# One Winograd block more in the first MLP product, its sums partly in PSUM, and one row operand on GpSimd

### What does this kernel compute?

```
D_MODEL = 1024; D_FF = 4 * D_MODEL; DEPTH = 2
h2 = rms_norm(x, w_norm2)
ff = jnp.square(jax.nn.relu(jnp.einsum('bsd,df->bsf', h2, w_ff1)))
x = x + jnp.einsum('bsf,fd->bsd', ff, w_ff2)
```

### What was edited?

Four things change together, in both layers.

- `CB` goes from 3 to 2: block 2 is a Winograd block now. The second whole block takes over the form by depth that the third had.
- The order of the seven products is P1, P5, P6, P2, P7, P3, P4, and some are summed in PSUM: P6 and then P7 go onto the banks of P1, P4 onto those too, and P3 onto those of P5. ScalarE copies P1, P1+P6 and P5 out in between (`copy_product`, three copies a block where there was one), VectorE makes three sums where it made seven, and ScalarE reads the fourth result (C21) straight from PSUM.
- The third row operand is summed by GpSimd (`third_sums`), six operations on 128 x 1152 elements.
- Weight slots are fixed per product (seven of the eight), and the order of work on ScalarE and VectorE around the blocks, the placing of the row operands of blocks 0 and 1 above all, is rewritten.

The diff, cut to its core:

```diff
-U_KVG, U_U, U_CONV, U_Q, U_OUT, U_FF, U_END = 0, 8, 12, 24, 32, 48, 60
+U_KVG, U_U, U_CONV, U_Q, U_OUT, U_FF, U_END = 0, 8, 12, 24, 32, 48, 56
-CB = 3
+CB = 2
-FORD = ("P1", "P2", "P5", "P6", "P7", "P4", "P3")
+FORD = ("P1", "P5", "P6", "P2", "P7", "P3", "P4")
-FACC = {"C11": 1, "U2": 2, "U3": 3, "C22": 4, "U4": 5, "C21": 6, "C12": 7}
+FACC = {"C11": 1, "C22": 2, "C12": 3}
+FCOPY = {"P1": 1, "P5": 2, "P6": 3}
...
+        def first_bank(b, kind):
+
+            if kind == "P2":
+                return 4
+            if kind in ("P5", "P3"):
+                return 0
+            return 2 if (FB - 1 - b) % 2 == 0 else 6
...
+            def third_sums():
+
+                pool.wait_ge(*norm_lo.at((2, TS, 1)))
+                pool.wait_ge(x_saved, 16 * T * (now["l"] + 1))
+                for pair in range(2):
+                    out = s_full[2][:, 2 * pair:2 * pair + 2, :]
+                    done = 4 * now["l"] + 2 * pair
+                    nc.gpsimd.tensor_tensor(out, s_part_rows(0, 0, 0, pair), s_part_rows(1, 0, 0, pair),
+                                            ALU.subtract).then_inc(s_part, 1)
+                    pool.wait_ge(s_part, done + 1)
+                    nc.gpsimd.tensor_tensor(out, out, s_part_rows(0, 0, 1, pair), ALU.add).then_inc(s_part, 1)
+                    pool.wait_ge(s_part, done + 2)
+                    nc.gpsimd.tensor_tensor(out, out, s_part_rows(1, 0, 1, pair), ALU.subtract).then_inc(s_third, 1)
...
+            def copy_product(b, kind, chunk, half):
+
+                if kind == "P1":
+                    rows_kept(2 * b)
+                act.wait_ge(f_used, fop(b, FORD.index(kind)))
+                nc.scalar.activation(quarter(b, chunk, half), product_banks(b, kind), ACT.Copy).then_inc(f_copy, 1)
...
                 if name == "C11":
-                    dve.wait_ge(t1_set, fblock(b) + 1)
+                    dve.wait_ge(f_copy, copied(b, "P1"))
                     dve.wait_ge(f_used, fop(b, FORD.index("P2")))
-                    ins = V.tensor_tensor(quarter(b, 0, 0), product_banks("P2"), quarter(b, 1, 0), ALU.add)
-                elif name == "U2":
...
+                    ins = V.tensor_tensor(quarter(b, 0, 0), product_banks(b, "P2"), quarter(b, 0, 0), ALU.add)
+                elif name == "C22":
+                    dve.wait_ge(f_copy, copied(b, "P5"))
                     dve.wait_ge(f_used, fop(b, FORD.index("P7")))
...
+                    ins = V.tensor_tensor(quarter(b, 1, 1), product_banks(b, "P7"), quarter(b, 1, 1), ALU.add)
+                else:
+                    dve.wait_ge(f_copy, copied(b, "P6"))
                     dve.wait_ge(f_used, fop(b, FORD.index("P3")))
...
+                    ins = V.tensor_tensor(quarter(b, 1, 0), product_banks(b, "P3"), quarter(b, 1, 0), ALU.add)
...
+                if kind in ("P6", "P7", "P3"):
+                    pe.wait_ge(f_copy, copied(b, {"P6": "P1", "P7": "P6", "P3": "P5"}[kind]))
                 if kind == "P4":
-                    pe.wait_ge(f_acc, acc_count(b, "C11"))
-                if kind == "P3":
-                    pe.wait_ge(f_acc, acc_count(b, "U2"))
+                    pe.wait_ge(f_acc, acc_count(b, "C22"))
...
-                ff1(1)
-                ff1_by_depth(2)
+                ff1_by_depth(1)
```

More of the change, by code:

```diff
@@ L409, in acc_count, with copied @@
             return len(FACC) * fblock(b) + FACC[name]
+        def copied(b, kind):
+            return len(FCOPY) * fblock(b) + FCOPY[kind]
         def row_number(b, k):
@@ L427, in program, with s_part_rows, product_banks @@
         s_full = tuple(view[:, 1] for view in (s1_full, s2_full, s3_full)) + (b_all[:, 1, 0:4, HR:ROWS],)
+        def s_part_rows(half, depth, part, pair):
+            k = 4 * depth + 2 * pair
+            return h_all[:, part, k:k + 2, half * HR:(half + 1) * HR].bitcast(F32)
         def quarter(b, chunk, half):
             return q[:, (2 * b + chunk) % 4, half * HR:(half + 1) * HR].rearrange("p (g n) -> p g n", g=2)
-        def product_banks(kind):
-            return ps[:, FBANK[kind]:FBANK[kind] + 2, 0:HG]
+        def first_bank(b, kind):
[4 more added lines that the diff above has]
+            return 2 if (FB - 1 - b) % 2 == 0 else 6
+        def product_banks(b, kind):
+            return ps[:, first_bank(b, kind):first_bank(b, kind) + 2, 0:HG]
         def ring_landed(n):
@@ L870, in _ @@
                 powers()
+                third_sums()
                 if l == DEPTH - 1:
@@ L1020, in f_high @@
                 i = FORD.index(kind)
[L1021 to L1025, removed]
+                if b > CB:
+                    act.wait_ge(f_used, fop(b - 1, i))
+                elif i < 4:
+                    act.wait_ge(*released(ids_of_w1(0) + i))
                 else:
-                    act.wait_ge(f_used, now["l"] * FOPS + m - 7)
+                    act.wait_ge(*released(ids_of_w1(1) + (0, 2, 1)[i - 4]))
                 if kind in FSUM:
@@ L1031, in f_high @@
                     act.wait_ge(f_in[FRAW[kind]], 16 * (fblock(b) + 1))
-                nc.scalar.activation(wh[:, fslot(b, i), :], raw[:, FRAW[kind], :], ACT.Copy).then_inc(f_hi, 1)
+                nc.scalar.activation(wh[:, i, :], raw[:, FRAW[kind], :], ACT.Copy).then_inc(f_hi, 1)
             def s_high(which, pair):
-                act.wait_ge(s_raw, now["l"] * 8 + 2 * which + pair + 1)
+                if which == 2:
+                    act.wait_ge(s_third, now["l"] * 2 + pair + 1)
+                else:
+                    act.wait_ge(s_raw, now["l"] * 6 + {0: 0, 1: 2, 3: 4}[which] + pair + 1)
                 pieces = slice(2 * pair, 2 * pair + 2)
@@ L1039, in s_high @@
                                      ACT.Copy).then_inc(s_hi, 1)
[L1041 to L1045, removed]
-            def relu_quarter(b, name, chunk, half):
-                n = ("C11", "C22", "C21", "C12").index(name)
-                act.wait_ge(f_acc, acc_count(b, name))
-                nc.scalar.activation(quarter(b, chunk, half), quarter(b, chunk, half), ACT.Relu).then_inc(f_relu, 1)
+            def copy_product(b, kind, chunk, half):
[3 more added lines that the diff above has]
+                nc.scalar.activation(quarter(b, chunk, half), product_banks(b, kind), ACT.Copy).then_inc(f_copy, 1)
+            def relu_quarter(b, name, chunk, half):
+                n = ("C11", "C22", "C12", "C21").index(name)
+                if name == "C21":
+                    act.wait_ge(f_used, fop(b, FORD.index("P4")))
+                    nc.scalar.activation(quarter(b, chunk, half), product_banks(b, "P4"), ACT.Relu).then_inc(f_relu, 1)
+                else:
+                    act.wait_ge(f_acc, acc_count(b, name))
+                    nc.scalar.activation(quarter(b, chunk, half), quarter(b, chunk, half), ACT.Relu).then_inc(f_relu, 1)
                 act.wait_ge(f_relu, 4 * fblock(b) + n + 1)
@@ L1304, in _ @@
                         s_high(which, pair)
-                relu_sq(1)
-                split(range(ids_of_w1(2), ids_of_w1(2) + 4))
+                    if which == 0:
+                        relu_sq(1)
+                f_high(CB, "P1")
+                f_high(CB, "P5")
+                f_high(CB, "P6")
+                f_high(CB, "P2")
                 rows_high(0, range(4))
                 last_high(0)
[L1310 to L1325, removed]
+                for pair in range(2):
+                    s_high(2, pair)
+                rows_kept(2)
+                for c in (2, 3):
@@ L1326, in _ @@
                     for g in range(GROUPS):
                         relu_part(c, g)
[L1328 to L1335, removed]
-                        f_high(b, "P4")
-                        f_high(b, "P3")
-                    else:
[L1339 to L1344, removed]
-                    relu_quarter(b, "C11", 0, 0)
[L1346 to L1351, removed]
-                        f_high(b + 1, "P7")
-                        f_high(b + 1, "P6")
+                copy_product(CB, "P1", 0, 0)
@@ new lines, in _ @@
+                f_high(CB, "P7")
+                f_high(CB, "P3")
+                f_high(CB, "P4")
+                for g in range(GROUPS):
+                    square_part(2, g)
+                copy_product(CB, "P5", 1, 1)
+                s_high(3, 0)
+                for g in range(GROUPS):
+                    square_part(3, g)
+                copy_product(CB, "P6", 1, 0)
+                s_high(3, 1)
+                rows_high(CB - 1, (0, 1, 2))
+                relu_quarter(CB, "C11", 0, 0)
@@ new lines, in _ @@
+                f_high(CB + 1, "P1")
+                last_high(CB - 1)
+                f_high(CB + 1, "P5")
+                relu_quarter(CB, "C22", 1, 1)
+                f_high(CB + 1, "P6")
+                rows_high(CB - 1, (3,))
+                f_high(CB + 1, "P2")
+                for b in range(CB + 1, FB):
+                    more = b + 1 < FB
+                    if b == CB + 1:
+                        copy_product(b, "P1", 0, 0)
```

(195 more changed lines are left out.)

53 lines of the change are left out of this document (12 added, 41 removed).

### What did one profiled run look like?

The page is one execution under the profiler, slowest core; times in us unless marked ns, Lnnn a source line. Parts: engine busy times, 40 slices in busy tenths (PEclk is TensorE's granted clock), DMA queues, the critical chain, the costliest instruction groups (busy, mean ns, idle before and its releaser), DMA issues.

```text
span 2182.3 us, 34116 instructions
## 1 busy us (share of the span) xinstructions
PE 2155.8 (99%) x13154; PEld 1931.8 (89%) x13154; DVE 1546.5 (71%) x2593; ACT 936.9 (43%) x1951; POOL 114.5 (5%) x207
## 2 busy tenths in 40 slices
PE   7999999999999999999999999999999999999998
PEld 6898788999999988888889987889999998888886
DVE  6424767888787787786863358578877787867768
ACT  5213833455555523323342158144655555223233
POOL 3300001000000000000122000010000000000002
PEclk9999999999999999999999999999999999999999
DMA  5210013344545786636312201223464549846363
GB/s 170 61 52 24 21 49 112 126 173 181 211 175 198 292 303 239 225 122 231 99 45 66 55 11 29 70 105 137 165 216 170 209 177 347 302 170 238 134 226 116
DMA packets 218001, 330.35 MB, mean 151 GB/s; under 512 B 14172, under 2 KB 104576, under 8 KB 217840
## 3 DMA queue, kind: packets, MB, share of 16 engines
q1 hardware_dynamic: 215776, 325.60, 42.1%
q0 software_dynamic: 2064, 2.57, 0.4%
HBM read 212.28 MB, written 115.64 MB: 150 GB/s over the span
## 4 chain that ended last, share of the span: by engine, by line
PE 95%; DVE 2%; DMA 1%; issue 1%; ACT 1%; POOL 0%; SPq 0%; DVEq 0%; ACTq 0%; POOLq 0%
PE ps L2169 30%; PE ps L2171 30%; PE ps L2170 30%; PE ps L2213 1%; PE ps L2322 1%; PE ps L2342 1%; DMA ff_ops<-row_op 1%; PE ps L2263 0%; PE ps L2275 0%; DMA x<-in_x_prompt 0%; PE ps L2299 0%; PE ps L2296 0%; DVE b_all L1586 0%; DVE xn L1434 0%; ACT q L953 0%
## 5 line engine op out<-in xcount | busy, mean ns | idle before, releaser
L2169 PE MATMUL ps<-h_all,w_hi 128*128 128x288 f32 (+1 forms) x1504 | 471.3, 313 | 1.5 <-DVE q L1720 1.2
L2171 PE MATMUL ps<-h_all,w_lo 128*128 128x288 f32 (+1 forms) x1504 | 470.1, 313 | 0.0
L2170 PE MATMUL ps<-h_all,w_hi 128*128 128x288 f32 (+1 forms) x1504 | 469.5, 312 | 0.0
L2169 PEld LDWEIGHTS ps<-h_all,w_hi 128*128 128x128 f32 x1504 | 282.2, 188 | 3.7 <-issue 1.8
L2170 PEld LDWEIGHTS ps<-h_all,w_hi 128*128 128x128 f32 x1504 | 282.2, 188 | 0.1
L2171 PEld LDWEIGHTS ps<-h_all,w_lo 128*128 128x128 f32 x1504 | 282.2, 188 | 0.0
L2169 PE MATMUL ps<-w_hi,h_all 128*128 128x512 f32 x576 | 232.0, 403 | 3.1 <-issue 2.9
L2171 PE MATMUL ps<-w_hi,h_all 128*128 128x512 f32 x576 | 225.6, 392 | 0.0
L2170 PE MATMUL ps<-w_lo,h_all 128*128 128x512 f32 x576 | 225.3, 391 | 0.0
L2169 PE MATMUL ps<-w_hi,ring_all 128*128 128x512 f32 x544 | 211.6, 389 | 0.0
L2170 PE MATMUL ps<-w_lo,ring_all 128*128 128x512 f32 x544 | 211.6, 389 | 0.0
(11 more groups left out here) (246 smaller groups left out, 4089.5 us busy)
## 6 DMA issues: line engine op xcount, KB each, us to landing
ff_ops<-row_op SPq DMA_DIRECT2D x128, 512.0 KB, 3.3
w_raw<-in_w_ff SPq DMA_DIRECT2D x128, 256.0 KB, 3.7
ring_all<-ff_ops SPq DMA_DIRECT2D x32, 1024.0 KB, 8.2
ring<-ff_ops SPq DMA_DIRECT2D x32, 1024.0 KB, 8.5
ff_raw<-q SPq DMA_DIRECT2D x96, 256.0 KB, 3.3
b_all<-in_w_ff SPq DMA_DIRECT2D x24, 1024.0 KB, 12.2
w_raw<-in_w_in SPq DMA_DIRECT2D x60, 256.0 KB, 3.3
ring<-ff_raw SPq DMA_DIRECT2D x12, 1024.0 KB, 5.6
```

What stands on the lines that cost most here:

```text
L2169: pe.matmul(out, sh, mh, start=first, stop=False)
L2170: pe.matmul(out, sh, ml, start=False, stop=False)
L2171: return pe.matmul(out, sl, mh, start=False, stop=last)
```

### How fast was the old version?

| | before |
|---|---|
| time, median of 3 runs | 2181.82 us (2181.06 to 2183.05) |
| profiled execution, its own time | 2184.08 us |
| its span | 2182.3 us |
| TensorE matmul busy | 2155.8 us (99%), 13154 instructions |
| VectorE busy | 1546.5 us (71%) |
| ScalarE busy | 936.9 us (43%) |
| GpSimd busy | 114.5 us (5%) |
| chain that ended last | TensorE 95%, VectorE 2%, DMA 1%, issue 1%, ScalarE 1% |

### What happened to the run time?

The kernel now needs 1.8% more time.

| | before | after |
|---|---|---|
| time, median | 2181.88 us (4 runs) | 2221.72 us (4 runs, 2220.68 to 2222.7) |
| ratio | | 1.0179, 95% interval 1.0167 to 1.0191 |
| span of the profiled execution | 2182.3 us | 2220.5 us |
| TensorE matmuls | 13154 | 13202 |
| VectorE busy | 1546.5 us | 1500.7 us |

The account below looks back on a forecast made before the run. TensorE was taken to bound the kernel, busy for all 42 us of the steady Winograd stretch. Matmul savings, removed waits and new entry waits gave 2181.8 - 5.5 - 1.2 + 1.0 = about 2176.1 us, range 2172.8 to 2182.5.

Parts of the forecast that it names:

- the one on GpSimd: Third row operand: six sums of 1.35 us leave VectorE, take GpSimd 12 to 18 us, needed after more than 30.
- The matmuls save 5.5 us, by 0.172 and 0.132 us each: One block per layer changes form, 24.7 us whole against 22.1 us Winograd: about 5.5 us less over two layers.
- Two waits for a sum of products, 1.2 us in all, go: VectorE's dropped sums of products take away two TensorE waits on such a sum, 1.2 us in all.
- The ScalarE copies between products that share a bank fit beside the product in between: Before products reuse a bank, ScalarE's copy of 0.65 to 0.75 us has another product of about 3.1 us beside it.
- VectorE gets slack from four sums fewer: In Winograd blocks VectorE loses four sums a block, 4 x 0.75 = 3.0 us, off the path, giving only slack.
- 0.5 us of waits at each entry: Entry to the Winograd blocks: TensorE waits 0.5 us each time, 1.0 us in the sum.
- The slower way that I named: VectorE or GpSimd late at both entries, TensorE standing 6 us a layer: 2188 us; slower had chance 0.11.

### Why was the prediction wrong?

The change was forecast at 2176.1 us (2172.8 to 2182.5), 5.7 us faster, and measured 2221.72 us, 39.8 us slower. The step that failed is the one on GpSimd: moving the sums of the third row operand to it was priced by whether GpSimd is done in time, and not by what it does to VectorE meanwhile.

**The main cause.** GpSimd's six sums of the third row operand in each layer, 128 x 1152 elements each, run beside VectorE's sums, and one holds up the other, just while VectorE makes the operands that everything at the entry to the Winograd blocks waits for. VectorE's operations of 1.35 us took 3.65 to 3.83 us beside them, and VectorE lost about 14.6 us a layer. TensorE then stood for 10.5 us in each layer, and worked at half clock after it. With the six sums replaced by two fills, so that the operand is not computed, the changed kernel took 2196.31 us, 13.0 us above before and not 39.8: 26.8 us are theirs (19 to 32 by the intervals). With the six sums on VectorE, as before, it took 2204.18 us, 20.9 above before, so moving them cost 18.9 us. Put alone into the kernel before, the same six sums made it 2206.11 us, 22.8 us slower.

The page "SBUF — State Buffer" of the Trainium skill, in its section "SBUF: two separate sides", says that VectorE and GpSimd share a port pair under an exclusive lock: whichever starts first has it for its whole instruction and the other fully blocks, and a VectorE operation with two inputs in this memory meets it only against a GpSimd operation that reads this memory. The trace agrees: about one operation of VectorE went through for each of GpSimd, and two fills of 2.07 us in all, which read nothing, left VectorE at 2.49 us for four operations.

**The second cause.** In the second Winograd block (block 3) VectorE's sums of products C11, C22 and C12 stand behind the weight parts of the next block, and these are late there, as the weights of block 4 are only loaded once the last part of block 3 is made (the load was issued at 473.9 us in the changed kernel, at 462.1 with the fills). TensorE stood 5.3 us a layer for C22, with a stretch at half clock. With the fills in place of GpSimd's sums, moving C11 and C22 ahead gave back 3.3 us, the wait having passed to C12; with C12 moved too the kernel took 2185.73 us, 3.1 above before. So 9.9 us are the order of these three sums (5 to 17 by the intervals).

Step by step:

- *The matmuls save 5.5 us, by 0.172 and 0.132 us each.* This held. Those two rates give 2 x 2.6 = 5.2 us; the 2.9 that the sum also took in, to come to 5.5, has no row behind it. The rate in the steady stretch is unchanged (304 matmuls in 40 us both times), the count rose by the 48 that the forms differ by, and with both losses cured TensorE was busy for 2.65 us less in the first layer (1073.48 us for 1076.13, at full clock both times). No run was quicker than before, though: with both losses cured 4.9 us of new waits and some 1.5 us of half clock ate the gain, and the spans were 2182.5 and 2182.3 us.
- *Two waits for a sum of products, 1.2 us in all, go.* They went, and 10.5 us came for C22. (They were set against 0.9 us of idling in one layer's window; one of the two, 0.6 us, lies in it.)
- *The ScalarE copies between products that share a bank fit beside the product in between.* They did: the changed kernel has no wait for a copy. Only when the waits for sums of products in block 3 were cured did 3.1 us for copies show.
- *VectorE gets slack from four sums fewer.* It did in the steady stretch, from 31.0 to 24.4 us busy in 600 to 640, and there it was worth nothing.
- *GpSimd's six sums take 12 to 18 us and have more than 30 us.* This is the step that failed. The duration came out a little above that (3.00 to 3.67 us each, 19.4 us in all; without VectorE beside it some 14 us, by the estimate in the last section). But I asked only whether GpSimd would be in time for its own operand, and it was: nothing waited for the third row operand. I sized it by a fill, which in the run with two fills left VectorE's durations as they were. What the runs showed in its place: 14.6 us lost on VectorE and 10.5 us of waiting on TensorE in each layer.
- *0.5 us of waits at each entry.* It was 10.5 us, and then some 2 us of half clock. The slower way that I named, at a chance of 0.11, had VectorE and GpSimd slow each other at the entry or the order of work hold them: that was the right mechanism, with 6 us a layer where GpSimd's sums took 13 (26.8/2).
- *The loss in block 3*, 5.3 us a layer and some 2 us of half clock, was in no step. I had read the entry as one stretch that ends with the first Winograd block, and did not follow VectorE's order into the next.

The order of ScalarE's queue, with the ReLU of chunk 1 behind the high parts of VectorE's sums, was the strongest rival for the first wait. With the ReLU moved ahead the kernel still took 2218.47 us, 35.1 above before, and TensorE waited 9.0 us a layer further on.

What stays open: about 2 us a layer at the start of the second MLP product, and how much of the entry would be left with the third operand on VectorE (2204.18 us) and the three sums in time; that pair was not tried. I work out 2204.2 - 9.9 = about 2194 us for it, as an estimate that takes the two to add up, which no run shows; it is still above before. The new order of products and the fixed weight slots were not run apart from the rest.

### What carries over to other kernels?

Moving element-wise work to an idle engine is free only if the two engines don't hold each other up: ask what the busy engine does in the same microseconds, and price the move by that engine's lengthened operations, not by whether the helper ends in time. Here six sums a layer that cost about 7.9 us on the busy engine cost 26.8 us on the idle one. Where a change cuts a buffer stage short, follow each in-order queue for two blocks past it, and count about 2 us of half clock on top of a wait of TensorE like the ones of 5.3 and 10.5 us here.

### What did the runs show of the hardware?

- A GpSimd sum and a VectorE sum add up and don't overlap. GpSimd's operations started 3.1 us apart while VectorE's beside them were those of 0.62 us, and 3.7 us apart with those of 1.35 us. Both fit a GpSimd operation of 2.4 us alone (an estimate: 3.1 - 0.62 and 3.7 - 1.35), each followed by one of VectorE, and six times 2.4 is 14.4 us, close to the 14.6 us that VectorE lost. The section "SBUF: two separate sides" of the page "SBUF — State Buffer" of the Trainium skill calls the shared port pair an exclusive lock and not a bandwidth split. The trace agrees: the two spacings give the same 2.4 us.
- With GpSimd's sums put alone into the kernel before, the same durations of VectorE came back to the hundredth: 9.92, 3.83 and 3.71 us.
- The 5.3 us wait, like that of 10.5 us, left TensorE at 0.50 of its clock (1.2 GHz) for the first microseconds after it; the waits of 0.6 us in the kernel before did not (1.00 throughout the windows read). In between it went both ways: behind the wait of 2.3 us at the start of the second MLP product in the changed kernel's second layer the clock was 0.50, and with the third row operand back on VectorE two waits of 2.4 us for the same operand, one in each layer, had a half clock behind the first and none behind the second.
